# Second pass of FFN 1: gates summed plainly from whole weight units, block products begin with its ups

**Trace summary.** The page is one execution under the profiler, slowest core; times in us unless marked ns, Lnnn a source line. Parts: engine busy times, 40 slices in busy tenths (PEclk is TensorE's granted clock), DMA queues, the critical chain, the costliest instruction groups (busy, mean ns, idle before and its releaser), DMA issues. The chain is left out here.

```text
span 1095.2 us, 12808 instructions; the slowest of 8 cores (1081.9 to 1095.2 us)
## 1 busy us (share of the span) xinstructions
PE 1055.1 (96%) x4982; PEld 870.7 (80%) x4982; DVE 692.4 (63%) x869; ACT 432.8 (40%) x618; POOL 180.6 (16%) x122
## 2 busy tenths in 40 slices
PE   9978999999999999999999999989989999989996
PEld 8767888888888888888888888777878776868875
DVE  5786665665656656656666654977422544689985
ACT  6642332414131323323131403641222354578875
POOL 0202222221222222222211001852000000000000
PEclk9998999999999999999999999989989999999997
DMA  9102121212121121212121604102453224399991
GB/s 268 41 2 75 39 77 37 60 39 59 39 58 58 47 69 39 78 39 58 39 60 37 192 1 135 39 20 83 119 160 106 58 62 156 132 319 331 324 343 51
DMA packets 32972, 108.12 MB, mean 99 GB/s; under 512 B 3704, under 2 KB 3984, under 8 KB 32656
## 3 DMA queue, kind: packets, MB, share of 16 engines
q1 hardware_dynamic: 32768, 107.25, 31.3%
q10 hardware_dynamic: 144, 0.05, 0.0%
HBM read 106.76 MB, written 0.52 MB: 98 GB/s over the span
## 5 line engine op out<-in xcount | busy, mean ns | idle before, releaser
L1114 DVE TENSOR_TENSOR fT<-fT,PS 128x512 f32<-128x512 f32 x160 | 107.3, 685 | 73.6 <-PE PS L894 73.5
L894 PE MATMUL PS<-h_hi,w_hi 128*128 128x512 f32 x320 | 124.6, 389 | 0.2 <-DVE h_lo L954 0.2
L894 PE MATMUL PS<-h_lo,w_hi 128*128 128x512 f32 x320 | 124.5, 389 | 0.0
L894 PE MATMUL PS<-h_hi,w_lo 128*128 128x512 f32 x320 | 124.5, 389 | 0.0
L531 DVE TENSOR_TENSOR w_lo<-w_raw,w_hi 128x1024 fp32r<-128x1024 f32 (+1 forms) x73 | 89.5, 1227 | 52.4 <-ACT w_hi L526 52.4
L862 PE MATMUL PS<-u_hi,w_hi 128*128 128x512 f32 x288 | 112.1, 389 | 1.6 <-ACT sg L922 1.6
L862 PE MATMUL PS<-u_hi,w_lo 128*128 128x512 f32 x288 | 112.0, 389 | 0.0
L862 PE MATMUL PS<-u_lo,w_hi 128*128 128x512 f32 x288 | 112.0, 389 | 0.0
L541 POOL TENSOR_TENSOR s_a<-w_raw 128x512 f32<-128x512 f32 x18 | 32.5, 1803 | 445.3 <-DMA w_raw<-in_weights 272.9
L862 PE MATMUL PS<-c,w_hi 128*128 128x512 f32 x288 | 90.4, 396 | 8.2 <-issue 6.1
L526 ACT ACTIVATE w_hi<-s_a 128x1024 fp32r<-128x1024 f32 x18 | 19.1, 1060 | 183.3 <-PE PS L894 165.8
(11 more groups left out here) (331 smaller groups left out, 2283.2 us busy)
## 6 DMA issues: line engine op xcount, KB each, us to landing
w_raw<-in_weights SPq DMA_DIRECT2D x110, 512.0 KB, 3.8
w_more<-in_weights SPq DMA_DIRECT2D x64, 512.0 KB, 13.9
fT<-in_xt SPq DMA_DIRECT2D x8, 512.0 KB, 13.4
xT<-in_xt SPq DMA_DIRECT2D x8, 512.0 KB, 5.7
w<-in_cmp_w SPq DMA_DIRECT2D x16, 256.0 KB, 3.6
early_gains<-in_early_gains SPq DMA_DIRECT2D x1, 1536.0 KB, 14.4
late_gains<-in_late_gains SPq DMA_DIRECT2D x1, 1024.0 KB, 11.0
out<-h_tok SPq DMA_DIRECT2D x2, 256.0 KB, 2.1
```

The lines of the kernel that those rows point to most:

```text
L894: mm = pe_.matmul(PS[:, bank, :], a, b, start=(c == 0 and s == 0), stop=(c == 1 and s == 2))
L1114: dve.tensor_tensor(half(fT, m, h), half(fT, m, h), src, ALU.add).then_inc(f_kept, 1)
```

**Starting point.**

| | before |
|---|---|
| time, median of 3 runs | 1094.14 us (1093.24 to 1154.87) |
| the profiled execution's own time | 1096.92 us |
| its span, slowest core (core 3) | 1095.2 us |
| spans of the eight cores | 1081.9 to 1095.2 us |
| PE busy | 1055.1 us (96%), 4982 matmuls |
| DVE busy | 692.4 us (63%) |
| ACT busy | 432.8 us (40%) |
| POOL busy | 180.6 us (16%) |
| DMA | 108.12 MB, mean 99 GB/s |
| granted TensorE clock, core 3, mean | 0.981 of full speed |

**Task.**

```python
def _rmsnorm(x, g):
    x32 = x.astype(jnp.float32)
    y = x32 * lax.rsqrt(jnp.mean(x32 * x32, axis=-1, keepdims=True) + EPS)
    return (y * g.astype(jnp.float32)).astype(x.dtype)

def _swiglu(u, wg, wu, wd):
    return (jax.nn.silu(u @ wg) * (u @ wu)) @ wd
...
f = _swiglu(_rmsnorm(h, ffn1_pre_g[i]), ffn1_w_gate[i], ffn1_w_up[i], ffn1_w_down[i])
h = h + 0.5 * _rmsnorm(f, ffn1_post_g[i])
```

**Patch.** Pass 1 now sums its gates plainly, from whole weight units 6 and 8, in the quarter order 0, 2, 1, 3, in four PSUM banks of their own. The seven-product scheme begins with its ups (`m == 1`), after the down rows of pass 0. The GpSimd sums of `m == 0` are gone, `c1` is made while the down rows run and is last of the input sums, and the queues of ScalarE and VectorE are ordered anew around it. All counts of `product_done`, `chain_kept`, `chain_added` and `weights_summed` go down by one matrix.

```diff
+PLAIN_GATES = [0, 2, 1, 3]
...
-    SPLITS += [("matrix", _g, j) for j in (0, 1, 2, 3)] + [("down", _t - 1, c) for c in range(2)]
+    SPLITS += [("matrix", _g, j) for j in (0, 1, 2, 3)] if _t > 1 else [("unit", 6, 0), ("unit", 8, 0)]
+    SPLITS += [("down", _t - 1, c) for c in range(2)]
...
     def slot_of(u):
-        return FIRST_SLOTS[u] if u < 4 else u % SLOTS
+        return FIRST_SLOTS[u] if u < 4 else {6: 0, 8: 3}.get(u, u % SLOTS)
...
+            if which == 0:
+                act.wait_ge(gu_ready, 10)
...
-        if m > 0:
+        if m == 1:
+
+            pool.wait_ge(gu_ready, 12)
+        else:
             pool.wait_ge(lo_ready, SPLIT_AT["matrix", m - 1, 1])
...
-    SUM_ORDER = {"c2": 0, "c3": 1, "c1": 2, "c4": 3}
+    SUM_ORDER = {"c2": 0, "c3": 1, "c4": 2, "c1": 3}
...
-            act.wait_ge(gu_ready, 8)
+            act.wait_ge(gu_ready, {"c1": 12, "c4": 8}[name])
...
+    def pe_plain_gates(pe_):
+
+        for n, q in enumerate(PLAIN_GATES):
+            h, c = divmod(q, 2)
+
+            pe_.wait_ge(*((gate_scaled, 3), (h_done, 3), (gate_scaled, 4), (h_done, 4))[n])
+            unit = 6 + 2 * c
+            pe_.wait_ge(lo_ready, SPLIT_AT["unit", unit, 0])
+            for k in range(KC):
+                w = [x[:, slot_of(unit), k * P:(k + 1) * P] for x in (w_hi, w_lo)]
+                for s, (a, b) in enumerate(passes(w, [half(x, k, h) for x in (u_hi, u_lo)])):
+                    mm = pe_.matmul(PS[:, q, :], a, b, start=(k == 0 and s == 0), stop=(k == KC - 1 and s == 2))
+            mm.then_inc(gu_ready, 1)
...
+    def dve_plain_scale(dve, n):
+
+        q = PLAIN_GATES[n]
+        dve.wait_ge(gu_ready, 8 + n + 1)
+        dve.wait_ge(hlo_ready, q + 1)
+        dve.tensor_tensor(sg[:, q, :], PS[:, q, :], rb_half(q // 2), ALU.mult).then_inc(gate_scaled, 1)
+
+    def act_plain_silu(act, n):
+        q = PLAIN_GATES[n]
+        act.wait_ge(gate_scaled, 4 + n + 1)
+        act.activation(sg[:, q, :], sg[:, q, :], ACT.Silu).then_inc(silu_done, 1)
...
+    def act_plain_gates(act):
+        act_sum_high(act, "c3")
+        act_plain_silu(act, 0)
+        act_sum_high(act, "c4")
+        act_plain_silu(act, 1)
+        for c in range(2):
+            act_split(act, "down", 0, c)
+        act_plain_silu(act, 2)
+        act_split(act, "matrix", 1, "0a")
+        act_split(act, "matrix", 1, "0b")
+        act_sum_high(act, "c1")
+        act_plain_silu(act, 3)
...
+    def dve_plain_gates(dve):
+        dve_more_inputs(dve, 0)
+        dve_sum_low(dve, "c3")
+        dve_plain_scale(dve, 0)
+        dve_more_inputs(dve, 1)
+        dve_sum_low(dve, "c4")
+        dve_plain_scale(dve, 1)
+        for c in range(2):
+            dve_split(dve, "down", 0, c)
+        dve_plain_scale(dve, 2)
+        dve_split(dve, "matrix", 1, "0a")
+        dve_split(dve, "matrix", 1, "0b")
+        dve_plain_scale(dve, 3)
+        for r in range(16):
+            dve_keep(dve, 0, r)
+            if r == 3:
+                dve_sum_low(dve, "c1")
...
-            pool_sums(pool, 0)
             for m in range(1, MATRICES):
                 pool_sums(pool, m)
...
-            act_silu(act, 0, 0)
+                if c == 5:
+                    act_silu(act, 0, 0)
...
-            act_split(act, "matrix", 0, 0)
+            act_split(act, "unit", 6)
             act_keep_row(act, 1)
             act_silu(act, 0, 2)
+            act_first_high(act, 2)
+            act_split(act, "unit", 8)
             act_sum_high(act, "c2")
-            act_first_high(act, 2)
-            act_split(act, "matrix", 0, 1)
             act_silu(act, 0, 3)
-            act_sum_high(act, "c3")
+            act_first_high(act, 3)
...
-            dve_split(dve, "matrix", 0, 0)
+            dve_split(dve, "unit", 6)
             dve_inputs(dve)
             dve_scale_gate(dve, 0, 2)
-            dve_sum_low(dve, "c2")
             dve_product(dve, 0, 2)
             dve_first_low(dve, 2)
-            dve_split(dve, "matrix", 0, 1)
-            dve_more_inputs(dve, 0)
+            dve_split(dve, "unit", 8)
+            dve_sum_low(dve, "c2")
             dve_scale_gate(dve, 0, 3)
-            dve_sum_low(dve, "c3")
+            dve_product(dve, 0, 3)
+            dve_first_low(dve, 3)
...
             for t in range(1, LAST):
-                pe_products(pe_, 2 * (t - 1))
                 if t == 1:
+                    pe_plain_gates(pe_)
 
                     pe_.wait_ge(rb_kept, 2)
+                else:
+                    pe_products(pe_, 2 * (t - 1))
                 for h in range(2):
                     pe_down(pe_, t - 1, h)
                 pe_products(pe_, 2 * (t - 1) + 1)
```

More of the change, by code:

```diff
@@ L446, in wait_consumed @@
             sp.wait_ge(lo_ready, SPLIT_AT["down", t, i - 4])
-        elif t in (0, LAST):
+        elif t in (0, LAST) or u in (6, 8):
             sp.wait_ge(lo_ready, SPLIT_AT["unit", u, 0])
@@ L451, in wait_consumed @@
             sp.wait_ge(lo_ready, SPLIT_AT["matrix", m, 3] if i >= 2 else SPLIT_AT["matrix", m, "0b" if m % 2 else 0])
-            sp.wait_ge(weights_summed, 4 * m + 4)
+            sp.wait_ge(weights_summed, 4 * (m - 1) + 4)
     def sp_load(sp, u):
@@ L500, in act_split @@
             if part in (1, 2):
-                act.wait_ge(weights_summed, 4 * m + 2 * part)
+                act.wait_ge(weights_summed, 4 * (m - 1) + 2 * part)
             else:
@@ L504, in act_split @@
             if part == 3:
[L505 to L508, removed]
+                act.wait_ge(product_done, NPROD * (m - 1) + 1)
+            elif m == 1 and part in ("0a", "0b"):
+                act.wait_ge(gu_ready, {"0a": 8, "0b": 10}[part])
             elif m % 2 == 0:
-                act.wait_ge(product_done, NPROD * (m - 1) + {0: 3, 1: 5, 2: 7}[part])
+                act.wait_ge(product_done, NPROD * (m - 2) + {0: 3, 1: 5, 2: 7}[part])
             elif part in ("0a", "0b"):
-                act.wait_ge(product_done, NPROD * (m - 1) + {"0a": 6, "0b": 7}[part])
+                act.wait_ge(product_done, NPROD * (m - 2) + {"0a": 6, "0b": 7}[part])
             else:
@@ L516, in act_split @@
             raw_wait(act, 6 * which + 4 + part)
-            act.wait_ge(product_done, NPROD * (MATRICES - 1) + 5 if which == LAST - 1 else NPROD * 2 * which + 3 + 2 * part)
+            if which == 0:
+                act.wait_ge(gu_ready, 10)
+            else:
+                act.wait_ge(product_done, NPROD * (MATRICES - 2) + 5 if which == LAST - 1 else NPROD * (2 * which - 1) + 3 + 2 * part)
         else:
@@ L523, in act_split @@
             elif which >= 6 * LAST:
-                act.wait_ge(product_done, NPROD * (MATRICES - 1) + {0: 3, 1: 5, 2: 7, 4: 7, 5: 7}[which - 6 * LAST])
+                act.wait_ge(product_done, NPROD * (MATRICES - 2) + {0: 3, 1: 5, 2: 7, 4: 7, 5: 7}[which - 6 * LAST])
         src, hi, _ = piece((kind, which, part))
@@ L538, in pool_sums @@
             raw_wait(pool, u)
-        if m > 0:
+        if m == 1:
+            pool.wait_ge(gu_ready, 12)
+        else:
             pool.wait_ge(lo_ready, SPLIT_AT["matrix", m - 1, 1])
         pool.tensor_tensor(s_a[:, 1, :], w2_, w3, ALU.add).then_inc(weights_summed, 1)
-        pool.wait_ge(weights_summed, 4 * m + 1)
+        pool.wait_ge(weights_summed, 4 * (m - 1) + 1)
         pool.tensor_tensor(s_a[:, 0, :], s_a[:, 1, :], w0, ALU.subtract).then_inc(weights_summed, 1)
-        if m > 0:
+        if m > 1:
             pool.wait_ge(lo_ready, SPLIT_AT["matrix", m - 1, 2])
         pool.tensor_tensor(s_b[:, 0, :], w0, w2_, ALU.subtract).then_inc(weights_summed, 1)
-        pool.wait_ge(weights_summed, 4 * m + 2)
+        pool.wait_ge(weights_summed, 4 * (m - 1) + 2)
         pool.tensor_tensor(s_b[:, 1, :], w1_, s_a[:, 0, :], ALU.subtract).then_inc(weights_summed, 1)
@@ L747, in act_b2_high @@
         act.wait_ge(xt_loaded[4 + c // 2], 32)
-        act.wait_ge(product_done, NPROD * (MATRICES - 1) + 4)
+        act.wait_ge(product_done, NPROD * (MATRICES - 2) + 4)
         act.activation(half(u_hi, c, 1), half(xT, c, 1), ACT.Copy, scale=gain_of("ffn1_pre_g", c)).then_inc(b2_hi, 1)
@@ L776, in gu_count @@
     def gu_count(t, q, i):
-        return (8 if t else 0) + 2 * q + i + 1
+        return (12 if t else 0) + 2 * q + i + 1
     def pe_gate_up(pe_, t, h, c, after_step=None):
@@ L786, in pe_gate_up @@
             pe_.wait_ge(silu_done, 4 * LAST)
-            pe_.wait_ge(chain_added, 3 * MATRICES)
+            pe_.wait_ge(chain_added, 3 * (MATRICES - 1))
             if q == 1:
@@ L830, in pe_products @@
             if i == 0:
-                if m == 0:
-                    pe_.wait_ge(silu_done, 3)
+                if m == 1:
+                    pe_.wait_ge(gate_scaled, 8)
                 elif m % 2 == 0:
@@ L837, in pe_products @@
                     pe_.wait_ge(h_done, 4 * t)
[L838 to L842, removed]
-            if i == 2:
[L844 to L849, removed]
+            if i == 1 and m > 1:
```

(68 more changed lines are left out.)

**Outcome.** Run time went down by 1.0%.

| | before | after |
|---|---|---|
| time, median | 1094.02 us | 1082.5 us |
| ratio, 95% interval | | 0.9897 [0.9878, 0.9915] |
| time of the profiled execution | 1096.92 us | 1081.93 us |
| its span, slowest core | 1095.2 us (core 3) | 1080.2 us (core 5) |
| PE busy, matmuls | 1055.1 us, 4982 | 1052.7 us, 4994 |

The kernel became 1.0% faster: 11.5 us by the medians, 9.3 to 13.3 us by the interval of the ratio. Each kernel had one slow execution among its four (1154.87 and 1157.96 us), which the medians contain and the ratio leaves out; without it the medians are 1093.89 and 1081.93 us.

What follows compares the result with a forecast made beforehand. The prediction took TensorE, busy for 96% of the span, as the bound: 12.9 us of waits and clock loss gone, less 2.7 us for 12 more matmuls, leaves 10.2 us; forecast 1084.5 us, range 1080.5 to 1090.5 us.

Steps and rivals of the forecast that it cites:

- The main cause: First seven-product matrix (pass 1's gates): TensorE's waits of 9.9 us and the clock loss go, 12.9 us, leaving 10.2 us net.
- The long wait as a matter of queue order: First seven-product matrix: the bank-freeing copy comes at 85.05 us, behind the c4 sum on VectorE; TensorE's longest wait, 6.1 us.
- The clock as a cost of its own: Behind the long wait: granted clock 0.50, some 6 us at half speed, costing about 3 us more.
- Twelve more matmuls: Pass 1's plain gates: 96 matmuls for 84, 12 x 0.222 us, costing 2.7 us.
- The down splits end within a microsecond of the down rows: End of the gates: VectorE's c3, c4, other work and down splits finish about when the down rows start; short wait possible.
- The feared case: First down row: VectorE's backlog only moved, TensorE waits as long and loses its clock again; 1094.1 + 2.7 = 1097 us.
- What hides behind the down rows: Down rows after the gates: c1 and the matrix sums run hidden behind them.
- The gain should reach the end: After the changed stretch: everything later is TensorE's queue, earlier by as much, so the 10.2 us should reach the end.

**Why the prediction was right, and what it left out.**

The forecast was 1084.5 us, and the kernel took 1082.5 us. Part of this closeness is luck: a term that the prediction didn't have brought 2.9 us at the first down row.

**The main cause.** The kernel became faster because TensorE no longer stands still in pass 1's gates. Before, it waited three times there, 6.1 + 2.2 + 1.6 = 9.9 us in the slowest core, and ran at half clock (a granted clock of 0.50) behind the longest wait. After, it doesn't wait at all there, and the stretch from the first gate matmul to the first down row fell from 31.9 to 21.8 us, by 10.1 us. The prediction had 10.2 us. Two runs show it from the other side. With the gates left as they were and only the c4 input sum moved behind the copies of partial results, the long wait shrank to 0.7 us, the stretch fell by 6.6 us and the kernel took 0.9944 of its time. So the scheme of seven products as such did not cause the long wait. What removed the other two waits, 3.8 us together, was not taken apart. With the gates plain and the first pass left in its old order, the stretch was 21.8 us and the kernel took 0.9905.

**The long wait as a matter of queue order.** The prediction said that the copy that frees the bank comes late, behind the c4 sum. Right: in the run that moved c4, the copies came at 79.86 us in place of 85.05 us, and 0.7 us was left of the 6.1 us.

**The clock as a cost of its own.** The prediction gave it about 3 us. The mechanism was right, the size too large. With 20 matmuls of no use in the wait the granted clock stayed at 1.00 (2.4 GHz) instead of 0.50 (1.2 GHz), and the stretch shrank by 2.2 us. The matmuls run at half clock from 85.7 us, where the copy ends, to somewhat over 90 us, 4.7 us rather than the 6 us that the prediction took; these lines of the kernel before, core 3, show both ends:

```profile
85.72 1.19 PE L862 MATMUL PS<-c,w_hi 128*128 128x512 f32 x2 [6.08 <-issue]
...
90.39 0.40 PE L862 MATMUL PS<-c,w_lo 128*128 128x512 f32 x1
```

```profile
90.00:92.00 2.00, 2.00 (x10) 1.58 (x10) 1.15 (x2) 1.07 (x1) 0.32 (x1) 0.95 0.38 154
```

There are 11 matmuls between the two, which take 2.5 us at full speed. A second small error went the other way: waits are counted from a matmul's modelled end, 0.39 us after its start, while matmuls follow each other every 0.227 us, so each of the three costs 0.16 us more than its row says. Together: 84 x 0.227 = 19.1 us, plus 9.9, plus 2.2, plus 0.5 makes 31.7 us, and core 3 measured 31.7 us. The two errors nearly cancel, and that is why the prediction's 10.2 us for the stretch came out. The Trainium skill says in "TensorE: Matmul & The Clock Gate", section "What's actually happening", that throttled is the default state and that activity releases it. The run with 20 matmuls in the wait agrees: work of no use kept the granted clock at 1.00.

**Twelve more matmuls.** Right: they were to cost 2.7 us, and 12 x 0.227 is 2.7 us. The 96 x 0.227 = 21.8 us (forecast 21.3 us, at 0.222 us each) are exactly the stretch measured, so TensorE does nothing there but its matmuls.

**The down splits end within a microsecond of the down rows.** Right and close: they end at 82.8 us, the down rows begin at 83.82 us. The feared case, that VectorE's backlog is only moved and TensorE waits for it at the first down row (1097 us), did not come, by a margin of 1.0 us.

**What hides behind the down rows.** Right: the GpSimd sums end at 91.0 us and c1 at 93.2 us, the down rows at 105.6 us. The sums and c1 seem to hinder each other. The two pieces of c1 take 3.09 us, and the last GpSimd sum runs on for 0.88 us beside them; the same work in c4, with no GpSimd sum beside it, takes 2.36 us. In the changed kernel with its first pass in the old order the last sum overlaps c1 by only 0.50 us, and c1 takes 2.72 us (slowest core):

```profile
93.76 2.72 DVE L752 TENSOR_TENSOR u_lo<-fT,u_hi 128x1024 fp32r<-128x1024 f32 x2
```

```profile
92.97 1.29 POOL L557 TENSOR_TENSOR s_b<-w_raw,s_a 128x512 f32<-128x512 f32 x1
```

The Trainium skill states in "SBUF — State Buffer", section "Who interferes with whom", that a VectorE instruction with two inputs from SBUF contends with a GpSimd instruction that reads SBUF; these rows fit that.

**The step that was missing.** The prediction's sum had no term for the first pass, though the diff reorders it: the first silu and gate-times-up product come ahead of the last input splits. That step, a stretch put at nothing, is the one that the prediction had wrong. The move shortened a wait of TensorE from 2.4 to 1.4 us, and behind it the clock no longer fell; the gates begin at 61.7 us instead of 64.6 us. The kernel before with only this move shows the same 1.4 us and 62.2 us, and the changed kernel without it shows 2.4 us and 64.4 us with GpSimd idle, so it is the order and not the missing GpSimd sums. So TensorE reaches the first down row 13.0 us earlier, not 10.2 us.

**The gain should reach the end.** Right within the noise. From the first down row of pass 0 to the last one of the last but one pass it is 563.3 us before and 562.8 us after, as means of the eight cores. Of the 13.0 us at the first down row the time shows 11.5 us, with 9.3 to 13.3 us as the interval; when both kernels were run once more, it was 13.1 us (0.988), and the mean of the eight cores' spans fell by 12.4 us. The cores differ most in the later part. From the start of the last row of the last but one pass to the end of the span a core takes between 423 and 438 us, whatever the kernel, and the slowest core sets the time. In the profile of the kernel before with only that move in the first pass, core 0 took 438.0 us and core 6 424.4 us. These are the windows of that part in both cores (length, busy us by engine, granted clock, DMA share, GB/s), then the waits of TensorE behind 690 us that differ, core 0 first:

```profile
656.50:1094.50 438.00, 413.61 (x2126) 339.46 (x2124) 277.56 (x357) 217.28 (x313) 50.42 (x33) 0.96 0.48 152
656.20:1080.60 424.40, 404.34 (x2126) 331.46 (x2124) 277.08 (x357) 217.60 (x313) 50.44 (x33) 0.98 0.48 157
```

```profile
PE PS L2268 <- DVE h_tok L2036: 2.9, 1, 2.9
...
PE PS L2355 <- DVE h L2164: 1.9, 2, 1.3
PE PS L1692 <- DVE w_lo L469: 1.5, 1, 1.5
```

```profile
PE PS L2268 <- DVE h_tok L2036: 1.1, 1, 1.1
...
PE PS L2355 <- DVE h L2164: 0.6, 1, 0.6
```

These waits account for 4.6 of the 13.6 us between the two cores, and all waits of that part together for 4.3 us. The rest is TensorE's own work: for the same 2126 matmuls it was busy 9.3 us longer, at a mean granted clock of 0.96 against 0.98. What makes one core wait longer and lose its clock there was not followed.

One case stays open. The kernel before with only that move reached the first down row 2.0 us earlier, but its ratio was 1.0001 [0.9982, 1.002], and its mean span fell by only 0.4 us. The same move in the changed kernel was worth 2.7 us at the first down row and about 2 us of the mean span. So in the kernel before the later part took most of it back, and no run shows why.

**What to carry to other kernels.**

When TensorE waits for a small copy that frees a bank, look at what stands ahead of that copy in the in-order queues before giving up the scheme that needs it: here moving one input sum gave 6.6 of the 10.1 us. Price a wait as the wait plus the half clock behind it. And sum over every queue that the diff touches, also the stretch ahead of the main edit. Where the end of a kernel varies by core more than the effect, measure at the border of the changed stretch and by the mean of the cores' spans too: 2.0 us at the border came to 0.4 us of the mean span in one kernel here, so a gain at the border isn't yet one at the end.

**What was not expected of the hardware.**

The first pass' wait made the clock fall or not, with little between them. In four runs (the kernel before, alone, with only c4 moved and with the 20 matmuls in its wait, and the changed kernel with its first pass in the old order) the wait was 2.4 us, and the granted clock fell behind it in 22 of 32 cores, and not in the others. In the other four it was 1.4 to 1.7 us, and it fell in none of 32. The windows of the changed kernel around the shorter wait, slowest core:

```profile
36.00:38.00 2.00, 0.87 (x4) 0.38 (x2) 1.12 (x2) 2.00 (x5) 0.00 (x0) 1.00 0.00 0
38.00:40.00 2.00, 1.71 (x7) 1.43 (x8) 2.00 (x4) 2.00 (x4) 0.00 (x0) 1.00 0.00 0
40.00:42.00 2.00, 2.00 (x10) 1.68 (x9) 1.85 (x2) 2.00 (x4) 0.00 (x0) 1.00 0.00 0
```

So one microsecond less of waiting, with the clock that it kept, brought the gates 2.4 us (in the kernel before) and 2.7 us (in the changed one) forward on average. The same wait costs two cores of one run differently: with 2.4 us the kernel before began its gates at 62.2 us in core 0, where the clock held, and at 66.7 us in core 1, where it fell and 2.1 us of waits for the first weights came on top.
